# TensorE products whose results nobody reads, put at the stage boundaries and in the experts' head of a hybrid decoder step

## What was changed

A helper issues n products of one pass with start and stop set, into a PSUM tile that is free at that place; no semaphore tells of them and nobody reads them. It is called at the end or at the head of stages (8, 24, 18, 30, 6, 20, 28, 3, 18, 7, 18 products, nearly all 128x512) and in the experts' stage: 22 of 128x324 into 36 rows at its head, 3 more after each of the first three token lists, and 20 of 128x512 ahead of the first expert's up product.

```diff
+def keep_warm(nc, acc, n, weights, data):
+    for _ in range(n):
+        nc.tensor.matmul(acc, weights, data, start=True, stop=True)
+
+def warm_x(T):
+    return one_pass(T["x_hi"][:, 0, 0:128]), one_pass(T["x_hi"][:, 0, 0:512])
...
 # projection, end
+                pe.wait_ge(s_ev, 3 * NX)
+                keep_warm(nc, turned[:, 0, 0:4, :], 8, *warm_x(T))
...
 # prompt attention
+                keep_warm(nc, gates.acc[0][:, :], 24, *warm_x(T))
                 gates.multiply(pe, 0, range(9))
...
                 tiles(pe, work)
+                keep_warm(nc, gates.acc[0][:, :], 18, *warm_x(T))
...
 # sample attention
+                keep_warm(nc, p_row[:, 0, :], 30, *warm_x(T))
                 unit(0)
...
                 turn_outputs(1)
+                keep_warm(nc, p_kt[0][:, :, :], 6, *warm_x(T))
...
 # prompt SSD
+                keep_warm(nc, p_yd[:, :], 20, *warm_x(T))
                 gates.multiply(pe, 0, range(6))
...
                 last.then_inc(s_hp, 1)
+                keep_warm(nc, gates.acc[0][:, :], 28, *warm_x(T))
...
 # sample SSD, ya_T of the attention as operand
+                keep_warm(nc, p_yd[:, 0, :], 3, T["ya_T"][:, 0, 0:128], T["ya_T"][:, 0, 0:512])
                 pe.wait_ge(s_ident, 16)
...
+                keep_warm(nc, p_yd[:, 0, :], 18, T["ya_T"][:, 0, 0:128], T["ya_T"][:, 0, 0:512])
...
 # merge, head
+                keep_warm(nc, p_a[2][:, :], 7, T["ya_T"][:, 0, 0:128], T["ya_T"][:, 0, 0:512])
                 pe.wait_ge(s_const, 32)
...
 # output projection and router, head
+                keep_warm(nc, p_l[:, :], 18, T["m_T"][:, 0, 0:128], T["m_T"][:, 0, 0:512])
                 for q in range(NQ):
...
 # experts
+                few, seen = L[:, 0, 0:NR], L[:, :, 0:NR]
+                unread = p_x[0:NR, :, :].rearrange("p k c -> p (k c)")[:, 0:TILES * NR]
+                keep_warm(nc, unread, 22, few, seen)
                 pe.wait_ge(s_ones, 1)
...
                 for n in range(AT_ONCE):
                     early_list(n)
+                    keep_warm(nc, unread, 3, few, seen)
...
                 turn(1)
+                keep_warm(nc, p_g[1][:, :], 20, one_pass(x_hi[:, 0, 0, :]), one_pass(x_hi[:, 0, 0:4, :]))
                 up(0)
```

More of the change, by code:

```diff
@@ L2543, in phase_experts @@
         raw = T["expert_raw"]
-        KF = FF // 128
+        KF, NR = FF // 128, 36
         w_hi, w_lo = sb("w_hi", [128, 3, WEIGHT]), sb("w_lo", [128, 3, WEIGHT])
```

## The program it belongs to

```python
xn = rms_norm(x, norm1_w)
q, k, v, z, xbc, dt, g_a, g_s = split(xn @ w_in)            # w_in 1024 x 6928
y_attn = attention(rope(q), rope(k), v, caches)             # 12 heads, three dilations
y_ssd  = ssd(z, xbc, dt, conv and state inputs)             # 16 heads, state 128
merged = sigmoid(g_a + b0) * (y_attn @ w_attn_br) + sigmoid(g_s + b1) * (y_ssd @ w_ssd_br)
h = x + merged @ w_out
h = h + hier_moe(rms_norm(h, norm2_w))                      # 32 experts, top 2 of 8 in one of 4 groups, 1024-512-1024
y = rms_norm(h, final_norm_w)                               # and the new caches and states
```

## Where the time went without the edit

| | |
|---|---|
| median of 3 runs | 2184.7 us (2180.73 to 2187.69) |
| profiled execution | 2187.37 us, span 2185.5 us |
| mean granted TensorE clock | 0.934 |
| busy: TensorE, VectorE, ScalarE, GpSimd | 87%, 55%, 37%, 18% |

### One profiled run, no edit

How to read it: one execution, slowest core, us unless ns; L and a number is a source line. 1 busy time by engine, 2 the same in 40 slices (tenths; PEclk the granted TensorE clock), 3 DMA queues, 4 the chain that set the end, 5 groups by cost and what they waited for, 6 DMA issues and landing times. The chain is left out here.

```text
span 2185.5 us, 29251 instructions
## 1 busy us (share of the span) xinstructions
PE 1899.6 (87%) x11737; PEld 1686.6 (77%) x11737; DVE 1201.7 (55%) x1224; ACT 818.8 (37%) x1173; POOL 390.8 (18%) x377
## 2 busy tenths in 40 slices
PE   7999999979986998888883897994899999999970
PEld 7899999978885987777652897883788888888850
DVE  5244443235654221555643554426888888888856
ACT  5211111123341321222232321213677777777732
POOL 0000000055523302011240000001831111111103
PEclk9999999989986999999986998996999999999985
DMA  6355555444427866233229434325999999999957
GB/s 227 128 166 166 166 166 166 143 148 138 127 81 190 212 169 201 92 114 104 80 70 321 141 104 133 128 85 207 351 420 407 407 406 402 402 408 406 401 211 261
DMA packets 203113, 472.97 MB, mean 216 GB/s; under 512 B 34519, under 2 KB 160887, under 8 KB 189922
## 3 DMA queue, kind: packets, MB, share of 16 engines
q1 hardware_dynamic: 134946, 319.29, 41.2%
q10 hardware_dynamic: 51440, 78.21, 9.8%
q0 software_dynamic: 16592, 73.60, 9.8%
HBM read 376.12 MB, written 121.93 MB: 228 GB/s over the span
## 5 line engine op out<-in xcount | busy, mean ns | idle before, releaser
L2736 DVE TENSOR_TENSOR k_w_lo<-expert_raw,k_w_hi 128x4096 fp32r<-128x4096 f32 x96 | 424.2, 4421 | 70.9 <-ACT k_w_hi L2680 70.9
L2680 ACT CAST k_w_hi<-expert_raw 128x4096 fp32r<-128x4096 f32 x96 | 348.4, 3633 | 107.2 <-PE k_pu L74 66.1
L72 PE MATMUL a_acc<-a_w_hi,x_hi 128*128 128x256 f32 x648 | 186.2, 287 | 0.3 <-DVE x_lo L229 0.3
L73 PE MATMUL a_acc<-a_w_lo,x_hi 128*128 128x256 f32 x648 | 184.3, 284 | 0.0
L74 PE MATMUL a_acc<-a_w_hi,x_lo 128*128 128x256 f32 x648 | 184.3, 284 | 0.0
L72 PEld LDWEIGHTS a_acc<-a_w_hi,x_hi 128*128 128x128 f32 x648 | 125.3, 193 | 0.7 <-DVE x_lo L229 0.5
L73 PEld LDWEIGHTS a_acc<-a_w_lo,x_hi 128*128 128x128 f32 x648 | 125.3, 193 | 0.0
L74 PEld LDWEIGHTS a_acc<-a_w_hi,x_lo 128*128 128x128 f32 x648 | 125.2, 193 | 0.0
L72 PE MATMUL k_pu<-k_w_hi,k_x_hi 128*128 128x512 f32 x256 | 105.0, 410 | 9.0 <-DVE k_w_lo L2736 9.0
L72 PE MATMUL k_po<-k_w_hi,k_h_hi 128*128 128x512 f32 x256 | 102.5, 400 | 10.6 <-DVE k_h_lo L2757 10.6
L72 PE MATMUL k_pg<-k_w_hi,k_x_hi 128*128 128x512 f32 x256 | 102.0, 399 | 2.7 <-DVE k_x_lo L2741 2.7
(11 more groups left out here) (458 smaller groups left out, 4853.3 us busy)
## 6 DMA issues: line engine op xcount, KB each, us to landing
expert_raw<-in_w_expert_gate SPq DMA_DIRECT2D x32, 2048.0 KB, 10.7
expert_raw<-in_w_expert_up SPq DMA_DIRECT2D x32, 2048.0 KB, 12.2
expert_raw<-in_w_expert_down SPq DMA_DIRECT2D x32, 2048.0 KB, 11.7
h<-in_cache_kv_w SPq DMA_DIRECT2D x72, 256.0 KB, 4.2
scratch_o_moe<-k_out ACTq DMA_DIRECT2D x32, 512.0 KB, 11.4
a_w<-in_w_in SPq DMA_DIRECT2D x15, 1024.0 KB, 7.2
scratch_u_tm<-h ACTq DMA_DIRECT2D x81, 128.0 KB, 2.1
scratch_o_moe<-h_zeros POOLq DMA_DIRECT2D x2, 4096.0 KB, 29.7
```

What stands on the lines that cost most here:

```text
L72: nc.tensor.matmul(out, one_pass(a_hi), one_pass(b_hi), start=(i == 0), stop=False)
L73: nc.tensor.matmul(out, one_pass(a_hi), one_pass(b_lo), start=False, stop=False)
L2680: nc.scalar.copy(one_pass(w_hi[:, kind, :]), raw[:, c % NRAW, :]).then_inc(s_hi, 1)
L2736: nc.vector.tensor_tensor(one_pass(w_lo[:, kind, :]), raw[:, c % NRAW, :], w_hi[:, kind, :], ALU.subtract).then_inc(s_lo, 1)
```

## Timing with the edit

Run time stayed within half a per cent, up by 0.33%.

The changed kernel takes 2192.7 us against 2185.97 us, the median of 20 runs of each: 1.0033 times the time before, 95% interval 1.0022 to 1.0044. It is slower by about 7 us, although the mean granted clock rose from 0.934 to 0.959. One of its 20 runs, in the slow state, took 2875.73 us at a granted clock of 0.645 and is left out of the ratio.

The account below looks back on a forecast made before the run. Stage heads (load, split, TensorE's first products) set the end, with first products at half clock. Gains of 11.6 us less 2 for a delayed barrier, about 9.5 us, gave 2175 us, range 2165 to 2184.

Parts of the forecast that it names:

- a barrier held back: Behind prompt attention: 18 fillers start at half clock, last some 6 us and hold the barrier back by about 2 us.
- a 128x512 filler follows the last by 0.23 us: Price for fillers at all places: 0.23 us each at full clock, 0.43 at half.
- The strongest way to the other side: Cold fillers, 0.43 us each, outlast the weights' arrival, delaying four heads 2 to 4 us each unwarmed: 2192 us; slower 0.07.
- if the fillers hold the clock: Condition for the gains at stage heads: full-clock products take 0.55 of their time in each stage's first 4 to 6 us.
- Prompt attention, 1.7 us expected: Head of prompt attention: first products at full clock instead of half gain 1.7 us of 3.6.
- Sample attention, 2.6 us expected: Head of sample attention: first products at full clock instead of half gain 2.6 us of 5.8.
- Prompt SSD, 2.7 us expected: Head of prompt SSD: first products at full clock instead of half gain 2.7 us of 6.
- Fits in the wait: Heads of stages: the 24, 30 and 20 fillers take 5.6, 7.0 and 4.7 us and fit.
- Output projection, 2.1 us expected: Head of the output projection: first products at full clock instead of half gain 2.1 us of 4.7.
- Sample SSD, 1.5 us expected: Sample SSD: 32 transposes take 6.9 us at half clock; only 1.5 us gain counted, since its later loads bind.
- Merge nothing: Merge: no gain; after its first transposes it waits 17.3 us more for rows by DMA, and the clock falls again.
- The experts' head, 1 us expected: Experts' head: gain of 1; the first up product waits 7.7 us for VectorE, which paces the start.

## Review

### Why the prediction was wrong

The prediction was 2175 us, a gain of about 9.5 us: 11.6 us from products that run at full clock at the heads of stages, less 2 us for a barrier held back. The kernel became 7 us slower (0.33%).

**The main cause of the measured outcome: the fillers in the later stages are plain f32 products and take 0.87 us each, not 0.23.** The kernel with these fillers alone took 2194.6 us, 0.35% more than before (0.22 to 0.48%); with the one-pass fillers alone it took 2184.3 us, the same as before within the interval (-0.22 to +0.03%); and with every filler in place but the f32 ones read as bf16, one pass each, it took 2186.5 us, again the same within the interval (-0.07 to +0.26%). The Trainium skill says in "FP8 and Floating Point Precision", section "TensorE Precision Notes", that true FP32 makes four passes through the array. The traces fit that, with 0.87 against 0.24 us, a factor of 3.7.

The step that failed first is the pricing of the fillers. The prediction gave one price for all ("a 128x512 filler follows the last by 0.23 us") and never looked at the operand types; the description of the change, too, calls all of them products of one pass. The helper wraps x_hi in a one-pass view, and passes ya_T, m_T and the logits as they are. At 0.87 us each, 18 behind sample SSD take 15.6 us in a stretch where the barrier came 11 us after TensorE's last product; all engines entered merge 4.9 us late. The 18 ahead of the output projection took 15.7 us where the first product used to come 9.4 us after the stage's start; it came 5.7 us late, 4.3 of them for the fillers. Part of that came back, since the products then found a clock of 1.00. The strongest way to the other side was named with its right shape (fillers that end after the weights are there) and a time of 2192 us, but it was put down to cold fillers in four heads, with a chance of 7%. That its time came so near the measured 2192.7 us is luck: only one head had cold fillers that ended late, and the f32 type was not in it.

How the loss divides: taking away the two groups of 18 brought the time from 0.33% to 0.13% above that of before (each number to about 0.11% either way), and the experts' 22 + 9 f32 fillers alone cost 0.11% (-0.01 to 0.23%). So roughly 0.2 of the 0.33% lie at the two stage boundaries. Where the rest lies is open; the experts' lists are the likeliest place. From that stage's start to the first expert's output three traces with f32 fillers took 1.3 to 2.1 us more than those without, but the changed kernel's own trace took 1.0 us less: the clock stayed at 1.00 through its first up product, which ran at 0.50 in the trace of before.

**The gains.** This is the second step that failed, and it would have been enough by itself: without any f32 filler the kernel took 2184.3 us and not 2175. The prediction expected 11.6 us from heads that run at full clock, "if the fillers hold the clock". Of this:

- Prompt attention, 1.7 us expected, none came. TensorE was idle for 3.7 us, through the barrier and until GpSimd's memset of the new stage, ahead of the fillers; the clock fell as they began, 24 of them took 7.2 us instead of 5.6, and the first product came 2.5 us after the weights were split. In the other four traces with these fillers it came 1.8 to 3.9 us after the split, so here the cold fillers that end late did come about. The first turned queries came 14.4 us after the split, 13.9 before; over all traces it is 13.7 to 15.8 us with these fillers and 13.9 to 14.7 without.
- Sample attention, 2.6 us expected, nothing that the traces show. TensorE stood still for 1.9 us between the last filler and the first product; the clock then dropped to 0.50 within about 2 us after the work had resumed. From the split of the weights to the first turned keys it took 8.0 to 9.7 us in five traces with fillers and 8.0 to 9.1 in three without. What follows the first products waits for VectorE's rotary (0.5 us in the changed kernel, 1.5 us with the clock held), and in the traces with fillers VectorE waited 1.6 to 3.0 us for the rotary table by DMA (0 to 0.4 us in the three without). Why the table lands later there is not shown.
- Prompt SSD, 2.7 us expected. TensorE stood still for 2.2 us, and the clock dropped as in sample attention. From the split to the first small sums it took 8.5 to 10.1 us with fillers, 9.9 to 11.3 without: 1 to 2 us may have come.
- With 38 and 30 fillers instead of 30 and 20 in these two heads the clock stayed at 1.00 in both, and the kernel still took 2185.2 us, 1.0001 of before. "Fits in the wait" was too weak a test: a filler that ends early leaves a gap in which the clock can be lost, one that ends late delays.
- Output projection, 2.1 us expected: here the overlong f32 fillers did hold the clock, by running until the work began, at the price above. Read as bf16 they ended 4.1 us too early and the clock was at 0.50 again.
- Sample SSD, 1.5 us expected: the three f32 fillers took 4.5 us and ended as the transposes could begin. The clock had fallen to 0.50 while they ran and was at 1.00 again from 1104 us on, so the 32 transposes took 5.1 us instead of 6.9.
- Merge nothing, as forecast: the wait of 17.4 us for its rows is still there.
- The experts' head, 1 us expected: with the one-pass fillers alone the wait ahead of the first up product shrank from 7.7 to 2.6 us, but that product starts no earlier (46.8 us after the stage's start, 46.5 before), and the first output comes 74.1 us after it, 73.8 before.

What was right: the 18 fillers behind prompt attention hold the barrier back by "about 2 us". From the start of the last output products to the next stage's first memset it took 9.1 us in the trace of the changed kernel, 9.1 to 9.7 in the four others that have them, and 7.4 to 7.5 in the three without them.

What stays open: whether the barrier's 1.7 us behind prompt attention, taken away with the longer fillers left in, would turn the one-pass part into a measurable gain. That was not run. Nor is it shown why a gap of about 2 us cost the clock in some traces and not in others.

### What to carry to other kernels

Price a filler by its operands' type as well as by its columns, and look up the same type in the trace: plain f32 cost 3.7 times the one-pass view here. A filler has to end with the wait it fills, neither 2 us early (the clock may fall all the same) nor late (it is a delay, and ahead of a barrier a delay for all engines), so it suits waits of steady length only. And a faster head pays only if TensorE's next wait does not take it back: ask first which engine or load the work behind the head waits for. A higher mean clock is no sign of a gain: it rose from 0.934 to 0.959 here while the time became longer.

### What the runs showed of the hardware

- The granted clock can drop after work has resumed: at the head of prompt SSD in the changed kernel TensorE stopped at 853.7 us, started at 855.92, and ran at 0.78 and then 0.50 in the two windows of 2 us from 856 on. In the kernel without the two groups of 18 it had stood still there for 2.4 us, and the clock stayed at 1.00.
- A plain f32 product of 128x512 is two records in the profile, each followed by the next in 0.43 us at full clock, so a count of records is twice the count of calls.
- Traces of the same instructions differ: a stage that nothing altered began 9.5 us earlier in one of them, while the medians of the same two kernels differ by 2.2 us. A table of the experts' stage kept VectorE waiting for 2.4 to 4.1 us in the eight traces.
